# Normed rows transposed and evicted one token stream at a time, and a layer's closing additions all on VectorE

**Profile.** One profiled execution on the slowest core, in us unless ns is written; L12 is line 12 of the kernel. 1 busy time (PEld: TensorE's weight loads), 2 busy tenths in 40 slices (PEclk: granted clock), 3 DMA queues, 4 the chain that ended last, 5 costly groups with the idle time before them and its releaser, 6 DMA issues.

```text
span 1793.5 us, 20932 instructions
## 1 busy us (share of the span) xinstructions
PE 1592.9 (89%) x7058; PEld 1175.3 (66%) x7058; DVE 1128.4 (63%) x1761; ACT 806.6 (45%) x1203; POOL 554.6 (31%) x479
## 2 busy tenths in 40 slices
PE   7888899799999898999999368789889889999993
PEld 3667557567654644888887256646787658888873
DVE  5577468756741324888888456437663438888883
ACT  2321255521100203888888343135421128888883
POOL 1565530000100010444444456460000104444442
PEclk9898999999999899999999679899899899999997
DMA  9242320124260063899998444230246087999982
GB/s 392 96 188 82 123 89 1 40 102 188 94 247 35 0 274 149 315 415 402 405 405 350 171 183 188 106 124 19 94 188 258 17 335 293 386 368 386 370 327 82
DMA packets 36629, 371.52 MB, mean 207 GB/s; under 512 B 4304, under 2 KB 4432, under 8 KB 16720
## 3 DMA queue, kind: packets, MB, share of 16 engines
q1 hardware_dynamic: 32672, 356.47, 50.7%
q0 software_dynamic: 3600, 13.11, 2.0%
q10 hardware_dynamic: 288, 1.05, 0.1%
HBM read 349.11 MB, written 21.50 MB: 207 GB/s over the span
## 4 chain that ended last, share of the span: by engine, by line
PE 72%; POOL 10%; DVE 9%; DMA 3%; issue 3%; ACT 2%; SPq 0%; DVEq 0%; POOLq 0%
PE PS L921 10%; PE PS L923 10%; PE PS L922 10%; PE PS L860 5%; PE PS L803 5%; PE PS L790 4%; PE PS L629 3%; PE PS L875 2%; POOL RR L2058 2%; PE PS L778 2%; PE PS L780 2%; PE PS L779 2%; POOL W_R L520 2%; PE PS L645 2%; PE PS L706 2%
## 5 line engine op out<-in xcount | busy, mean ns | idle before, releaser
L923 PE MATMUL PS<-VS_R,HT_R 128*128 128x512 f32 x768 | 302.0, 393 | 0.0
L1383 ACT ACTIVATE VS_R<-W 128x1024 fp32r<-128x1024 f32 x256 | 265.3, 1064 | 60.1 <-PE PS L923 52.6
L2132 POOL TENSOR_TENSOR W_R<-W,VS_R 128x1024 fp32r<-128x1024 f32 x64 | 162.1, 2533 | 324.3 <-ACT VS_R L1383 324.3
L1912 DVE TENSOR_TENSOR W_R<-W,VS_R 128x1024 fp32r<-128x1024 f32 x192 | 241.6, 1299 | 31.2 <-ACT VS_R L1383 29.0
L921 PE MATMUL PS<-VS_R,OT_R 128*128 128x512 f32 x512 | 203.7, 398 | 0.0
L922 PE MATMUL PS<-W_R,OT_R 128*128 128x512 f32 x512 | 200.9, 392 | 0.0
L923 PEld LDWEIGHTS PS<-VS_R,HT_R 128*128 128x128 f32 x768 | 145.7, 190 | 31.4
L921 PE MATMUL PS<-VS_R,HT_R 128*128 128x512 f32 x256 | 104.8, 409 | 8.1 <-DVE HT_R L1939 6.7
L922 PEld LDWEIGHTS PS<-W_R,OT_R 128*128 128x128 f32 x512 | 97.1, 190 | 19.5
L921 PEld LDWEIGHTS PS<-VS_R,OT_R 128*128 128x128 f32 x512 | 97.2, 190 | 19.3
L2113 POOL TENSOR_TENSOR QT<-STG 128x512 f32<-128x512 f32 (+1 forms) x16 | 21.4, 1340 | 245.9 <-DVE STG L1779 245.9
(11 more groups left out here) (268 smaller groups left out, 3433.4 us busy)
## 6 DMA issues: line engine op xcount, KB each, us to landing
W<-in_moe_w_gate SPq DMA_DIRECT2D x32, 2048.0 KB, 8.3
W<-in_moe_w_up SPq DMA_DIRECT2D x32, 2048.0 KB, 13.9
QT<-in_moe_w_down SPq DMA_DIRECT2D x16, 2048.0 KB, 9.9
KTM<-in_moe_w_down SPq DMA_DIRECT2D x16, 2048.0 KB, 9.6
W<-in_ada_w SPq DMA_DIRECT2D x12, 2048.0 KB, 8.8
W<-in_w_g SPq DMA_DIRECT2D x8, 2048.0 KB, 7.5
KTM<-in_ada_w SPq DMA_DIRECT2D x6, 2048.0 KB, 7.8
VS<-in_ada_w SPq DMA_DIRECT2D x5, 2048.0 KB, 12.1
```

What stands on the lines that cost most here:

```text
L923: last = mm(ps[:, :], xl[:, xs], wh[:, ws], start=False, stop=final)
L1383: fn(HIGH[p], ESLOT[3 * j + x][:, 1024 * p:1024 * (p + 1)], ACT.Copy).then_inc(e("e_high"), 1)
L1912: tt(ELOW[3 * j + x][:, cols], ESLOT[3 * j + x][:, cols], HIGH[p], ALU.subtract).then_inc(e("e_low"), 1)
L2132: gt(ELOW[3 * j + x][:, 3072:4096], ESLOT[3 * j + x][:, 3072:4096], HIGH[3], ALU.subtract).then_inc(e("e_plow"), 1)
```

**Old kernel.**

| | before |
|---|---|
| median of 3 runs | 1799.43 us |
| the profiled execution: time, span | 1795.63 us, 1793.5 us |
| TensorE matmul busy | 1592.9 us (89%) |
| VectorE busy | 1128.4 us (63%) |
| ScalarE busy | 806.6 us (45%) |
| GpSimd busy | 554.6 us (31%) |
| chain that ended last, by engine | PE 72%, POOL 10%, DVE 9%, DMA 3%, issue 3%, ACT 2% |
| granted TensorE clock, mean | 0.938 |
| granted TensorE clock, 1005 to 1047 us | 0.55, with 6.30 us of matmul busy |

**Reference program.**

```python
for l in range(2):
    h_lat = modulate(rms_norm(x, attn_norm_g[l]), sh_a, sc_a)
    h_ctx = modulate(rms_norm(xc, attn_norm_g[l]), mods_c[0], mods_c[1])
    ...                     # projections of h, two attention branches, gates, output projection
    x = x + g_a * merge_branches(p_lat, o_m, o_d, lp, lam_init)
    if not last:
        xc = xc + mods_c[2] * merge_branches(p_ctx, oc_m, oc_d, lp, lam_init)
    f_lat = modulate(rms_norm(x, ffn_norm_g[l]), sh_f, sc_f)
    if last:
        x = x + g_f * grouped_moe(f_lat, router_w, router_b, lp)
    else:
        ...                 # the same for both streams together, each with its own g_f
```

**Patch.** The transposes go by stream, then by tile, then by block `k`; two blocks of one stream share a bank (512 columns), so a stream takes four banks, opened together ahead of its first transpose. A tile is transposed once it is scaled. VectorE evicts banks 0 and 2 of a stream, ScalarE banks 1 and 3. The additions into `X` that close a layer, until now on GpSimd but for the last tile's, are all on VectorE. The SyncE wait before the experts' first weight loads names the last bank of the new order.

```diff
--- before.py
+++ after.py
@@ -529,7 +529,7 @@
 
         def after_layer(eng, l, t):
 
-            after(eng, *(("dve_x", (l, 1, t)) if t == nq_of(l) - 1 else ("pool_x", (l, t))))
+            after(eng, "dve_x", (l, 1, t))
 
         def streams(n):
 
@@ -600,12 +600,16 @@
             def hidden_t(l, f):
 
                 nt = TILES if f == 0 else nq_of(l)
-                after(pe, "dve_xn", (l, f, nt - 1))
-                for k in range(KD):
-                    ps = bank_open(pe, ("hT", l, f, k))
-                    for t in range(nt):
-                        last = tp(ps[:, t * P:(t + 1) * P], XN[:, t, k * P:(k + 1) * P], ident)
-                    product(last, ("hT", l, f, k))
+                for s, c0, cn in streams(nt * P):
+                    ps = [bank_open(pe, ("hT", l, f, s, b)) for b in range(4)]
+                    t0, t1 = c0 // P, (c0 + cn) // P
+                    for t in range(t0, t1):
+                        after(pe, "dve_xn", (l, f, t))
+                        for k in range(KD):
+                            at = (k % 2) * cn + (t - t0) * P
+                            last = tp(ps[k // 2][:, at:at + P], XN[:, t, k * P:(k + 1) * P], ident)
+                            if t == t1 - 1 and k % 2:
+                                product(last, ("hT", l, f, s, k // 2))
 
             def project(l, kind, t, half):
 
@@ -1056,7 +1060,7 @@
 
                 for s in (2, 3):
                     chunk_free(sp, *last_in_slot[l, s])
-                after(sp, "pe_hT", ("hT", l, 1, KD - 1))
+                after(sp, "pe_hT", ("hT", l, 1, streams(nq * P)[-1][0], 3))
                 ex = [sp.snap(weights(j, j)) for j in range(2)]
                 load_w(ex[0], 0, 0)
                 load_w(ex[0], 0, 1)
@@ -1170,16 +1174,18 @@
                     ada_row(2)
                     ada_row(3)
                 after(act, "dve_scl", (l, f))
-                for k in range(1, KD, 2):
-                    ps = bank_read(act, ("hT", l, f, k))
-                    if (l, f, k) == (0, 0, 1):
-                        first_hidden(act)
-                    for s, c0, cn in streams(nt * P):
-                        ins = fn(HT[:, k, c0:c0 + cn], ps[:, c0:c0 + cn], ACT.Identity,
-                                 bias=MODS[:, l, 24 * f + k, s:s + 1], scale=SCLS[:, l, f, k, s:s + 1])
-                        last = s == streams(nt * P)[-1][0]
-                        sig(ins, "act_hT", (l, f, k) if last else (l, f, k, s))
-                    last_read(("hT", l, f, k), "act_hT", (l, f, k))
+                if (l, f) == (0, 0):
+                    first_hidden(act)
+                st = streams(nt * P)
+                for s, c0, cn in st:
+                    for b in (1, 3):
+                        ps = bank_read(act, ("hT", l, f, s, b))
+                        for k in (2 * b, 2 * b + 1):
+                            at = (k % 2) * cn
+                            key = (l, f, k) if (s, k) == (st[-1][0], KD - 1) else (l, f, k, s)
+                            sig(fn(HT[:, k, c0:c0 + cn], ps[:, at:at + cn], ACT.Identity,
+                                   bias=MODS[:, l, 24 * f + k, s:s + 1], scale=SCLS[:, l, f, k, s:s + 1]), "act_hT", key)
+                        last_read(("hT", l, f, s, b), "act_hT", key)
 
             def prep(l):
                 early, late = norm_tasks(l)
@@ -1569,15 +1575,18 @@
 
             def hidden(l, f):
                 nt = TILES if f == 0 else nq_of(l)
-                for k in range(0, KD, 2):
-                    ps = bank_read(dve, ("hT", l, f, k))
-                    if (l, f, k) == (0, 0, 0):
-                        first_hidden(dve)
-                    st = streams(nt * P)
-                    for s, c0, cn in st:
-                        sig(ts(HT[:, k, c0:c0 + cn], ps[:, c0:c0 + cn], SCLS[:, l, f, k, s:s + 1], MODS[:, l, 24 * f + k, s:s + 1], ALU.mult, ALU.add),
-                            "dve_hT", (l, f, k) if s == st[-1][0] else (l, f, k, s))
-                    last_read(("hT", l, f, k), "dve_hT", (l, f, k))
+                if (l, f) == (0, 0):
+                    first_hidden(dve)
+                st = streams(nt * P)
+                for s, c0, cn in st:
+                    for b in (0, 2):
+                        ps = bank_read(dve, ("hT", l, f, s, b))
+                        for k in (2 * b, 2 * b + 1):
+                            at = (k % 2) * cn
+                            key = (l, f, KD - 2) if (s, k) == (st[-1][0], 5) else (l, f, k, s)
+                            sig(ts(HT[:, k, c0:c0 + cn], ps[:, at:at + cn], SCLS[:, l, f, k, s:s + 1], MODS[:, l, 24 * f + k, s:s + 1], ALU.mult, ALU.add),
+                                "dve_hT", key)
+                        last_read(("hT", l, f, s, b), "dve_hT", key)
 
             def wide(col, n, w):
 
@@ -1954,9 +1963,8 @@
                     after(dve, "act_yw", (l, t))
                     link(stt(y0, y1, WTS[:, t, 1:2], y0, ALU.mult, ALU.add))
                     sig(tt(y0, y0, GATE[:, t // LTILES, :], ALU.mult), "dve_yg", (l, t))
-                    if t == nq_of(l) - 1:
-                        after(dve, "dve_yg", (l, t))
-                        sig(tt(X[:, t, :], X[:, t, :], y0, ALU.add), "dve_x", (l, 1, t))
+                    after(dve, "dve_yg", (l, t))
+                    sig(tt(X[:, t, :], X[:, t, :], y0, ALU.add), "dve_x", (l, 1, t))
 
             start()
             for l in range(DEPTH):
@@ -2156,12 +2164,6 @@
                         pool.indirect_dma_start(YG[t][k], None, Ys[0:SORTED, :],
                                                 bass.IndirectOffsetOnAxis(ap=SLOT[:, t, k:k + 1], axis=0)).then_inc(sem(f"y_gathered{t}"), 16)
 
-            def combine(l):
-
-                for t in range(nq_of(l) - 1):
-                    after(pool, "dve_yg", (l, t))
-                    sig(gt(X[:, t, :], X[:, t, :], YG[t][0], ALU.add), "pool_x", (l, t))
-
             start()
             for l in range(DEPTH):
                 norm(l, 0)
@@ -2172,7 +2174,6 @@
                 scatter(l)
                 experts(l)
                 gather(l)
-                combine(l)
 
 
 def kernel(**inputs):
```

**Effect.** New time over old: 0.9954, so close to no change.

| | before | after |
|---|---|---|
| median of 16 runs each | 1799.67 us (1797.53 to 1803.52) | 1790.85 us (1786.61 to 1798.02) |
| ratio, 95% interval | | 0.9954 (0.9945 to 0.9963) |
| the profiled execution: time, span | 1795.63, 1793.5 us | 1788.68, 1786.6 us |

A forecast was written before the change was run, and what follows sets the result against it. TensorE bounds long stretches; at the short seams between, a serial VectorE, GpSimd and ScalarE chain does. 6.0 + 1.7 + 1.4 + 0.8 - 0.8 = 9.1 us, so 1799.4 - 9.1 = 1790.3 us, range 1786.0 to 1796.0 us.

The forecast's parts named there:

- The seam between the layers: Ahead of layer 1's projections: additions all on VectorE and transposes after the first scaled tile start the projections some 6 us earlier.
- The way to the other side: Halt between streams holds TensorE at its lower clock into the projections, weight loads absorb the earlier start; near 1803 us.
- The end of the launch: Closing passes: the 2.99 us pass loses its GpSimd neighbour and returns to about 1.3 us, gaining 1.7 us.
- Layer 0's experts' norm: Transposes there start near 585.3 instead of 588.10, less late evictions and a bank wait: about 1.4 us gained.
- Layer 1's experts' norm: Transposes of the experts' norm in layer 1: about 0.8 us gained.
- The first set of transposes: Starts at 37.89 behind other TensorE work, cannot start earlier; bank wait and later last bank cost about 0.8 us.
- Little of the earlier start given back later: Behind layer 1's seam: weight loads issued by 1025.5 us land before they are needed, so little is given back.

**Why the prediction was right in its sum, and where its steps missed.**

**The main cause is the additions.** With only the closing additions moved from GpSimd to VectorE the kernel took 1791.8 us against 1798.9 (ratio 0.9959); with everything 0.9954; with only the transposes changed 0.9998. And with the full change plus four GpSimd additions beside VectorE whose results nobody reads, 1.0007. On GpSimd the additions were dear because VectorE's passes beside them took 3.0 to 3.3 us in the kernel before instead of 1.2 to 1.3 us, on the path both before layer 1's norm and at the end of the launch.

Step by step, in the profiles:

- *The seam between the layers, forecast 6.0 us.* Measured 5.87 us (38.28 to 32.41 us from the first gather issue to the first projection). The last addition was to end 22.9 us after that issue and did so after 23.0; the transposes were to start after 24.2 us and did after 24.1. With the additions alone the seam was 34.74 us, so 3.5 us come from them: the last addition ended 2.6 us sooner, and the transposes started 1.1 us sooner behind it, as GpSimd was free for the roots of the norm. The other 2.3 us come from the order of the transposes. The way to the other side that the forecast named, TensorE held at its lower clock into the projections and weight loads that absorb the earlier start, did not come: the first 15.8 us of the projections ran at a granted clock of 1.00, and they waited for the last eviction, not for a load.
- *The end of the launch, forecast 1.7 us.* Measured 1.17 us. The three closing passes shrank by 1.72 us (5.52 to 3.80), but they began 0.56 us later after the gather issue (11.38 instead of 10.82 us): the addition of the first tile now stands ahead of them in VectorE's queue. The forecast took the gain of the pass and left out this price.
- *Layer 0's experts' norm, forecast 1.4 us.* Measured 0.2 us. The router started 1.84 us sooner, but its 64 matmuls then ran at a granted clock of 0.57 instead of 0.66 and took 12.25 instead of 10.62 us. TensorE now stands still twice more briefly (2.26 and 1.83 us) instead of once for 4.96 us; the transposes got the full clock (1.00 instead of 0.70) and the router the lower level. The forecast priced the work ahead of the router and not the clock in it. This is the step that failed. In four of the five profiles with this order at the experts' norms the output projection's end and the router's end lie 21.8 to 22.0 us apart, in the three with the old order 22.1 us; in the fifth, the second profile of the changed kernel, it is 20.9 us, a gain of 1.2 us: there the transposes ran at 0.71 and the router at 0.64 in 11.08 us.
- *Layer 1's experts' norm, forecast 0.8 us.* Measured 2.6 us: 0.65 us from the earlier start and 1.9 us from the router at 0.71 instead of 0.50. The latter isn't certain. The five profiles with this order gain 0.65, 2.2, 2.2, 2.6 and 2.6 us; in the one of 0.65 us, which had the old order at the attention norms, the router took 6.98 us at 0.50, as before.
- *The first set of transposes, forecast a cost of 0.8 us.* Measured 6.47 against 6.55 us from its start to the projections. That looks like no cost, but the transposes ran at a granted clock of 1.00 instead of 0.68. At 1.00 the old order took 5.01 us (in the kernel with everything changed but the attention norms), so the cost at like clock is 1.5 us; at 0.70 to 0.73 the new order took 7.38 to 7.78 us, 0.8 to 1.2 us more than the old. The step was right or a little small; the clock hid it in the first profile.
- *Little of the earlier start given back later.* This can't be told to a microsecond. The stretches from first projection to output projection spread over 483.5 to 488.6 us in layer 0 and 326.3 to 331.1 us in layer 1 in eight profiles, among them two of the same kernel (484.8 and 487.4 us). The longer ones have the lower mean granted clock (layer 0: 0.94 up to 484.8 us, 0.92 to 0.93 from 486.2 us on); no order of the transposes goes with it.

So the sum of 9.1 us met the 8.3 us that the ratio gives (6.7 to 9.9 by its interval), but its parts were not those forecast: too much counted at the end of the launch and at layer 0's experts' norm, too little at layer 1's. That they cancel is luck. The transposes alone showed about 3.3 us less in their trace (1.77 at the seam, 2.21 up to the end of layer 1's router and 0.16 up to that of layer 0's, less 0.83 at the first set) and gave none in the launch times (0.9998, at best 3.4 us); the additions alone showed 4.7 us less (seam and end) and gave 7.4 (4.9 to 9.9). What makes up these differences stays open: they are as large as the scatter of the long stretches, and one profile a kernel can't settle it. The clock may be part of it: the launches with the additions alone had a mean granted clock of 0.9380, those of the kernel before 0.9349, and within the latter a time shorter by about 1.0 us went with each 0.001. The new order at the attention norms gains 2.3 to 2.6 us at the seam in every profile, gives 0.8 to 1.5 us of it back at the first set of transposes, and shows no gain in the launch times (0.9954 and 0.9955 with it, 0.9946 without, intervals of 0.0009 to 0.0019 to each side); what takes the rest, if it is not chance, is not shown.

**What to carry to other kernels.**

Before you give a short pass to GpSimd to relieve VectorE, look at what VectorE does meanwhile: if its passes have two inputs in SBUF, as here, the pass beside GpSimd's grew by 1.4 to 2.1 us, more than the 1.23 us that the addition takes on VectorE itself, and whoever needs the result waits 2.3 to 3.4 us for GpSimd's. A start that TensorE makes earlier can be taken back by the clock of what follows, as in layer 0, where 1.84 us became 0.2 us; read the granted clock of the next stage too, and compare two kernels' times for a stage only at like clock. And a gain of 2 us seen at one place of a trace needs launch times to confirm it.

**What the runs showed of the hardware that was not expected.**

- A pass that waits for its turn shows the wait as its own busy time: GpSimd's addition of 128x1024 lasts 2.34 us where it finds VectorE idle and 3.31 to 3.38 us where it starts during a VectorE pass, and VectorE's pass behind it 3.24 to 3.38 us. In the timeline of the kernel before, the first addition, which found VectorE idle, and the VectorE pass that started beside it:

```profile
1019.44 2.34 POOL L2163 TENSOR_TENSOR X<-X,OT 128x1024 f32<-128x1024 f32 x1 [0.53 <-DVE OT L1956]
1019.74 3.12 DVE L1955 SCALAR_TENSOR_TENSOR OT<-OT,WTS 128x1024 f32<-128x1024 f32 x1 [0.38 <-ACT OT L1451]
```

Four such VectorE passes lost 7.6 us of busy time and the four additions brought 4.9 us, so VectorE's busy time fell there by 2.7 us though it got more work; over the whole launch it fell by 3.5 us.
- Small GpSimd operations stretch too: the 128x1 multiply-add of a root takes 0.19 us alone and up to 1.6 us beside other work.
- The same matmuls at the same place of the same program take different times: layer 0's 64 router matmuls 12.25 us at a granted clock of 0.57 in one profile of the changed kernel and 11.08 us at 0.64 in the other. The clock has two levels, 0.5 and 1.0 (1.2 and 2.4 GHz), and the mean changes with where the switch falls: in the first profile the router ran at 0.98 for its first 1.8 us and at 0.50 from there on, in the second at 1.00 and 0.91 for its first 3.4 us and then at 0.50. The Trainium skill, "TensorE: Matmul & The Clock Gate", section "Part 1: The HAM clock gate (the "warmup" mystery)", says that the number of matmuls at the lower clock differs between runs of one kernel; these two profiles agree.
